# Dense experts on TensorE in the place of gathered ones, in a two-block network on one core

**Profiler page.** How to read it: one execution, slowest core, us unless ns; L and a number is a source line. 1 busy time by engine, 2 the same in 40 slices (tenths; PEclk the granted TensorE clock), 3 DMA queues, 4 the chain that set the end, 5 groups by cost and what they waited for, 6 DMA issues and landing times. The chain is left out here.

```text
span 2714.2 us, 29086 instructions
## 1 busy us (share of the span) xinstructions
PE 2403.0 (89%) x10699; PEld 1562.3 (58%) x10699; DVE 1922.2 (71%) x4112; ACT 627.8 (23%) x1798; POOL 683.8 (25%) x698
## 2 busy tenths in 40 slices
PE   7999999999999999999998878877978789877776
PEld 6974559947984689588554424634536445432222
DVE  5886648777787577835788876677887868864444
ACT  2001211001001210000233333332333433332222
POOL 1110101000100011000353444344444444443332
PEclk9999999999999999999999999988999889999999
DMA  9885936865884298684899999999999999999997
GB/s 384 339 331 200 362 124 265 334 236 201 314 330 168 99 340 328 254 325 189 356 422 421 421 421 419 421 403 416 417 418 420 420 412 411 421 398 421 422 421 325
DMA packets 120532, 931.73 MB, mean 343 GB/s; under 512 B 15133, under 2 KB 16565, under 8 KB 20422
## 3 DMA queue, kind: packets, MB, share of 16 engines
q0 software_dynamic: 94032, 670.65, 61.0%
q1 hardware_dynamic: 26358, 259.23, 23.9%
HBM read 928.74 MB, written 1.09 MB: 343 GB/s over the span
## 5 line engine op out<-in xcount | busy, mean ns | idle before, releaser
L1464 PE MATMUL psF<-ring,p_diag 128*128 128x512 f32 x1792 | 866.7, 628 | 242.3 <-ACT p_diag L1924 242.3
L2894 DVE SCALAR_TENSOR_TENSOR ring<-ring,h 128x1024 f32<-128x1024 f32 x512 | 621.2, 1224 | 346.5 <-DMA ring<-in_peer_uv_dram,lamt 343.5
L751 POOL DMA_INDIRECT ring<-in_peer_uv_dram,lamt x512 | 591.0, 1154 | 964.5 <-PE psF L1464 760.0
L1464 PEld LDWEIGHTS psF<-ring,p_diag 128*128 128x128 f32 x1792 | 337.5, 198 | 701.2 <-ACT p_diag L1924 358.5
L1063 PE MATMUL psR<-hT,ring 128*128 128x256 f32 x1280 | 282.9, 379 | 0.0
L1063 PEld LDWEIGHTS psR<-hT,ring 128*128 128x128 f32 x1280 | 240.1, 190 | 31.0
L1915 ACT ACTIVATE small<-small 128x2 f32<-128x2 f32 x255 | 51.8, 203 | 820.1 <-DVE ring L2894 819.9
L579 POOL DMA_DIRECT2D mring<-in_mod_t_dram x80 | 42.9, 536 | 494.6 <-DVE mring L2193 494.6
L1924 ACT ACTIVATE p_diag<-ident,small 128x128 f32<-128x128 f32 x446 | 158.2, 395 | 8.3
L1918 ACT ACTIVATE small<-small,gout 128x1 f32<-128x1 f32 x510 | 122.3, 287 | 8.4
L579 POOL DMA_DIRECT2D M<-in_mod_t_dram x40 | 21.3, 533 | 401.1 <-DVE M L2193 371.2
(11 more groups left out here) (414 smaller groups left out, 3273.9 us busy)
## 6 DMA issues: line engine op xcount, KB each, us to landing
ring<-in_gu_t_dram SPq DMA_DIRECT2D x44, 2048.0 KB, 11.7
mring<-in_mod_t_dram POOLq DMA_DIRECT2D x80, 1024.0 KB, 7.2
M<-in_mod_t_dram POOLq DMA_DIRECT2D x40, 1024.0 KB, 7.8
ring<-in_down_t_dram SPq DMA_DIRECT2D x20, 2048.0 KB, 10.2
mring<-in_tail_w_dram SPq DMA_DIRECT2D x40, 1024.0 KB, 9.4
ring<-in_conv_in_t_dram SPq DMA_DIRECT2D x12, 2048.0 KB, 8.4
ring<-in_gla_in_t_dram SPq DMA_DIRECT2D x6, 2048.0 KB, 9.5
ring<-in_out_t_dram SPq DMA_DIRECT2D x6, 2048.0 KB, 8.6
```

Of the source, the lines that this page charges most:

```text
L751: pool.indirect_dma_start(out=pair(n % PAIRS), out_offset=None, in_=rows, in_offset=bass.IndirectOffsetOnAxis(ap=s_idx[:, c:c + 1], axis=0 ...
L1464: ins = pe.matmul(psF[:, b, f * HALF:(f + 1) * HALF], p_diag[:, n % PAIRS, :], row_v(n % PAIRS)[:, f * HALF:(f + 1) * HALF], start=(i == 0 ...
L2894: dve.scalar_tensor_tensor(row_u(c), row_u(c), 1.0, h[:, b, :], ALU.mult, ALU.mult, accum_out=p_dots[:, c:c + 1]).then_inc(dot_done, 1)
```

**Starting point.**

| what | value |
|---|---|
| time, median of three runs | 2718.53 us (2716.65 to 2719.03) |
| span of the profiled execution (its own time) | 2714.2 us |
| PE busy | 2403.0 us, 89% |
| VectorE (DVE) busy | 1922.2 us, 71% |
| ScalarE (ACT) busy | 627.8 us, 23% |
| GpSimd (POOL) busy | 683.8 us, 25% |
| mean granted TensorE clock | 0.972 of 2.4 GHz |
| read from HBM | 928.74 MB, 343 GB/s over the span |
| moved by the queue of the gathers (software_dynamic) | 670.65 MB |

**Computes.**

```
def peer_ffn(h, w_q, sub_keys, u, v):          # u, v: 16384 x 1024 in each of the two layers
    def chunk(xc):                             # 128 tokens
        q = (xc @ w_q).reshape(128, 8, 2, 128)
        s = einsum('thpd,pnd->thpn', q, sub_keys)      # 8 heads, two halves, 128 keys each
        sv, si = top_k(s, 16)
        cand_s = sv[:, :, 0, :, None] + sv[:, :, 1, None, :]
        cand_i = si[:, :, 0, :, None] * 128 + si[:, :, 1, None, :]
        top_s, pos = top_k(cand_s, 16)                 # 16 experts of each head, 128 of a token
        idx = take_along_axis(cand_i, pos)
        g = softmax(top_s)
        act = gelu(einsum('td,thkd->thk', xc, u[idx]))
        return einsum('thk,thkd->td', g * act, v[idx])
...
for i in range(2):
    h = x * scale + shift
    f = short_conv_mixer(h, ...) if i == 0 else diff_attention(h, ...)
    x = layer_norm(ALPHA * x + gate * f, ...)
    h = x * scale + shift
    x = layer_norm(ALPHA * x + gate * peer_ffn(h, ...), ...)
```

**Patch.** The gathers go, and with them the slots, the dot products on VectorE and the diagonals. In their place every one of the 16,384 experts of a layer is computed for all 256 tokens. The weights, laid out on the host as 64 pairs of tiles for u and 64 for v (1 MB each), stream through four homes. TensorE makes 64 pairs of psR banks from u (16 matmuls of 256 columns each), ScalarE stores the gelu of the first 28 pairs in SBUF. VectorE makes all choices of a layer in one row meanwhile. Then come 32 groups of eight tokens: VectorE builds for each token a one-hot matrix of its 128 first keys, weighted by g, and one of its second keys; one matmul of 128 columns for each token turns the two into a 128 by 128 table of weights in PSUM, four tokens interleaved; VectorE multiplies the part that belongs to finished tiles by those tiles, and ScalarE copies the part of the later tiles into their place, where the pairs 28 to 63, made by TensorE between the groups, are multiplied by it. Last, 512 matmuls of 512 columns take the tiles and v to the sum of each block. Queries, attention and layer norms of layer 1, which ran beside rows before, now stand between the two layers of experts, for both token blocks together.

```diff
--- before.py
+++ after.py
-GROUP = 2
-STEPS = NSLOT // GROUP
+TILES = NK
+TILE_PAIRS = TILES // 2
+FIRST_PAIRS = 28
+CHOSEN_PAIR = 14
+GROUP = 8
+GROUPS = T // GROUP
+UV_HOMES = 4
+AHEAD = 3
+def pairs_at(g):
+    return FIRST_PAIRS + g * (TILE_PAIRS - FIRST_PAIRS) // GROUPS
...
+    tiles = big[:, 0:TILES * T].rearrange("p (j t) -> p j t", t=T)
+    uv_home = [mring_second, pdiag_brow[:], M_flat[:, 0:2048], h[:].rearrange("p b n -> p (b n)")]
+    slots_of = [M_flat[:, 2048 + 2048 * i:4096 + 2048 * i].rearrange("p (t s n) -> p t s n", t=GROUP, s=2) for i in range(2)]
...
+    def group_banks(g):
+        return psF[:, g % 2, :].rearrange("p (h j t) -> p h j t", h=2, t=4)
+    def group_tiles(g):
+        return tiles[:, :, g * GROUP:(g + 1) * GROUP].rearrange("p j (h t) -> p h j t", h=2)
...
+        def load_uv(n):
+            if n >= UV_HOMES:
+                uv_done(n - UV_HOMES)
+            sp.dma_start(uv_home[n % UV_HOMES], a["uv_t"][n // (2 * TILE_PAIRS), n % (2 * TILE_PAIRS)])\
+                .then_inc(uv_loaded[n % UV_HOMES], 16)
...
-    def pool_gathers(pool):
...
-            pool.indirect_dma_start(
-                out=pair(n % PAIRS), out_offset=None, in_=rows,
-                in_offset=bass.IndirectOffsetOnAxis(ap=s_idx[:, c:c + 1], axis=0),
-            ).then_inc(pair_loaded[n % PAIRS], 16)
...
-        def rows(phase, g):
...
-                pe.wait_ge(diag_ready, by_tensor(n + 1))
-                for f in range(2):
-                    ins = pe.matmul(psF[:, b, f * HALF:(f + 1) * HALF], p_diag[:, n % PAIRS, :],
-                                    row_v(n % PAIRS)[:, f * HALF:(f + 1) * HALF],
-                                    start=(i == 0), stop=(i == NSLOT - 1), skip_group_check=True)
-                ins.then_inc(v_used, 1)
...
+        def tile_pair(p, c):
+            w = have_uv().rearrange("p (s k n) -> p s k n", s=2, k=KD)
+            ps = psR[:, c % 4, :]
+            if 4 <= c < FIRST_PAIRS + 4:
+                pe.wait_ge(tile_stored, FIRST_PAIRS * p + c - 3)
+            elif c >= 4:
+                pe.wait_ge(tile_mixed, (TILE_PAIRS - FIRST_PAIRS) * p + c - FIRST_PAIRS - 3)
+            for s in range(2):
                 for k in range(KD):
+                    ins = pe.matmul(ps[:, s * T:(s + 1) * T], w[:, s, k, :], hT[:, k, :], start=(k == 0), stop=(k == KD - 1))
+            ins.then_inc(tile_full, 1)
+            uv_taken.next()
+        def turn_chosen(p, b):
+            pe.wait_ge(chosen_ready, TB * p + b + 1)
+            for i, v in enumerate((c_first, c_second, c_gate)):
+                ins = pe.transpose(psF[:, b, i * P:(i + 1) * P], v[:, b, :], ident[:])
+            ins.then_inc(chosen_full, 1)
+        def group(p, g):
+            pe.wait_ge(slots_built, GROUPS * p + g + 1)
+            if g < 2:
+                pe.wait_ge(chosen_stored, TB * p + g + 1)
+            else:
+                pe.wait_ge(group_stored, GROUPS * p + g - 1)
+            slots = slots_of[g % 2]
+            for t in range(GROUP):
+                ins = pe.matmul(group_banks(g)[:, t // 4, :, t % 4], slots[:, t, 0, :], slots[:, t, 1, :], start=True, stop=True)
+            ins.then_inc(group_full, 1)
+        def value_pair(p, c, blocks, last):
+            w = uv_home[(2 * TILE_PAIRS * p + TILE_PAIRS + c) % UV_HOMES].rearrange("p (s n) -> p s n", s=2)
+            for s in range(2):
+                j = 2 * c + s
+                for b in blocks:
+                    for f in range(2):
+                        ins = pe.matmul(psF[:, b, f * HALF:(f + 1) * HALF], tiles[:, j, b * P:(b + 1) * P],
+                                        w[:, s, f * HALF:(f + 1) * HALF], start=(j == 0), stop=(j == TILES - 1),
+                                        skip_group_check=True)
+            if last:
+                ins.then_inc(value_used, 1)
+            return ins
+        def experts(p):
+            for c in range(FIRST_PAIRS):
+                if c == CHOSEN_PAIR:
+                    turn_chosen(p, 0)
+                tile_pair(p, c)
+            turn_chosen(p, 1)
+            for g in range(GROUPS):
+                group(p, g)
+                for c in range(pairs_at(g), pairs_at(g + 1)):
+                    tile_pair(p, c)
+            pe.wait_ge(tile_stored, FIRST_PAIRS * (p + 1))
+            pe.wait_ge(group_stored, GROUPS * (p + 1))
+            for c in range(TILE_PAIRS):
+                if c >= FIRST_PAIRS:
+                    pe.wait_ge(tile_mixed, (TILE_PAIRS - FIRST_PAIRS) * p + c - FIRST_PAIRS + 1)
+                have_uv()
+                uv_taken.next()
+                if c < TILE_PAIRS - 3:
+                    value_pair(p, c, range(TB), True)
+                if c == 2:
+                    pe.wait_ge(tile_mixed, (TILE_PAIRS - FIRST_PAIRS) * (p + 1))
+                    late_row(row_second, late_col(10 if p else 8, 2))
+                if c == 6:
+                    pe.wait_ge(gate_copied, 2 * p + 1)
+                    if p:
+                        late_row(row_first, ln_col[:, 2, 0, :])
+                        late_row(row_second, ln_col[:, 2, 1, :])
+                    else:
+                        late_row(row_second, ln_col[:, 0, 0, :])
+            for b in range(TB):
+                for c in range(TILE_PAIRS - 3, TILE_PAIRS):
+                    ins = value_pair(p, c, (b,), b == TB - 1 and c < TILE_PAIRS - 1)
+                ins.then_inc(experts_summed, 1)
...
         def tail():
...
-            for phase in range(4):
-                for g in range(0 if phase else FIRST_GROUPS, STEPS):
-                    rows(phase, g)
-                    next(beside[phase], None)
-                for _ in beside[phase]:
-                    pass
+            queries(0, 0, query_units(0, 0)[AHEAD + 1:])
+            turn_a(h, 1, "turn", 0, 1)
+            have_a("turn", 0, 1, 1)
+            queries(0, 1, query_units(0, 1))
+            pe.wait_ge(unit_stored, front_units)
+            pe.wait_ge(a_stored, a_units.n)
+            experts(0)
+            attend()
+            turn_a(seen, 0, "turn", 1, 0)
+            keys_a(1)
+            late_row(psF[:, 0, :], ln_col[:, 1, 1, :])
+            have_a("keys", 1)
+            queries(1, 0, query_units(1, 0))
+            turn_a(seen, 1, "turn", 1, 1)
+            have_a("turn", 1, 1, 1)
+            queries(1, 1, query_units(1, 1))
+            pe.wait_ge(a_stored, a_units.n)
+            pe.wait_ge(late_row_taken, 2 * TB)
+            experts(1)
         pe.wait_ge(const_ready, 1)
...
+        def tile_pair(p, c, done):
+            ps = psR[:, c % 4, :].rearrange("p (s t) -> p s t", s=2)
+            dst = tiles[:, 2 * c:2 * c + 2, :]
+            act.wait_ge(tile_full, TILE_PAIRS * p + c + 1)
+            if done < T:
+                ins = act.activation(dst[:, :, done:], ps[:, :, done:], ACT.Gelu)
+            if done:
+                act.activation(ps[:, :, 0:done], ps[:, :, 0:done], ACT.Gelu).then_inc(tile_gelu, 1)
+            else:
+                ins.then_inc(tile_stored, 1)
...
+        def store_chosen(p, b):
+            act.wait_ge(chosen_full, TB * p + b + 1)
+            act.activation(ijT[b], psF[:, b, 0:2 * P].rearrange("p (s t) -> p s t", s=2), ACT.Copy)
+            act.activation(gT[b], psF[:, b, 2 * P:3 * P], ACT.Copy).then_inc(chosen_stored, 1)
+        def group(p, g, j0):
+            act.wait_ge(group_mixed, GROUPS * p + g + 1)
+            act.activation(group_tiles(g)[:, :, j0:, :], group_banks(g)[:, :, j0:, :], ACT.Copy)\
+                .then_inc(group_stored, 1)
...
-        def rows(phase, g):
...
-        def rows(phase, g):
...
+        def build(p, g):
+            if g == 0:
+                dve.wait_ge(chosen_stored, TB * p + 1)
+            if g == GROUPS // 2:
+                dve.wait_ge(chosen_stored, TB * p + 2)
+            if g >= 2:
+                dve.wait_ge(group_full, GROUPS * p + g - 1)
+            b, first = divmod(g * GROUP, P)
+            tokens = slice(first, first + GROUP)
+            slots = slots_of[g % 2]
+            link(dve.tensor_tensor(slots, count.unsqueeze(1).unsqueeze(1).to_broadcast([P, GROUP, 2, P]),
+                                   ijT[b][:, :, tokens].rearrange("p s t -> p t s").unsqueeze(3).to_broadcast([P, GROUP, 2, P]),
+                                   ALU.is_equal))
+            dve.tensor_tensor(slots[:, :, 0, :], slots[:, :, 0, :], gT[b][:, tokens].unsqueeze(2).to_broadcast([P, GROUP, P]),
+                              ALU.mult).then_inc(slots_built, 1)
+        def mix_group(p, g, j0):
+            dve.wait_ge(group_full, GROUPS * p + g + 1)
+            part = group_tiles(g)[:, :, 0:j0, :]
+            dve.tensor_tensor(part, part, group_banks(g)[:, :, 0:j0, :], ALU.mult)\
+                .then_inc(group_mixed, 1)
+        def mix_pair(p, c, done):
+            dve.wait_ge(tile_gelu, (TILE_PAIRS - FIRST_PAIRS) * p + c - FIRST_PAIRS + 1)
+            part = tiles[:, 2 * c:2 * c + 2, 0:done]
```

(322 more changed lines are left out.)

863 lines of the change are left out of this document (263 added, 600 removed).

**Estimate beforehand.** The tail was taken as bound by DMA, moving to TensorE and VectorE after the change. Experts begin at 1,335 us, then layer 0 500, attention 120, norm and queries 45, layer 1 510, end 15: 2,525 us, range 2,440 to 2,640.

**After the run.** The edit cost 29.7% of the run time.

| | before | after |
|---|---|---|
| time, median of four runs each | 2717.59 us | 3524.14 us (3521.61 to 3525.34) |
| ratio | 1 | 1.297, 95% interval 1.295 to 1.299 |
| span of the profiled execution | 2714.2 us | 3523.6 us |
| PE busy | 2403.0 us, 89% | 3430.0 us, 97% |
| DVE busy | 1922.2 us, 71% | 1528.7 us, 43% |

The kernel is 806 us slower. The forecast was 2,525 us, faster than before, so it missed by 999 us and on the wrong side. These are the head and the last chain of the page after (part 4 gives shares of the span, by engine and by line).

What follows compares the result with a forecast made beforehand.

Steps and rivals of the forecast that it cites:

- until the experts begin: Start of the tail: without the early gathers, the experts of layer 0 begin near 1,335 us.
- experts of layer 0: Dense experts of the first layer: 500 us, from pairs 99, groups 176 and value matmuls 225, ending at 1,835 us.
- attention, norms and queries of layer 1: Between the two expert layers: attention, no longer hidden, 120 us, norm and queries 45; some 165 us back on the path.
- experts of layer 1: Dense experts of the second layer: 510 us, as choices start late.
- last norm and store: End of the kernel, after the experts of layer 1: 15 us.
- Bytes halved, DMA freed: Tail's transfers: 537 MB of gathers, 1,270 us, become 134 MB a layer, about 320 us; the limit moves to TensorE and VectorE.
- VectorE's 5.0 us a group: Each of 32 groups: 2.3 + 1.2 us building and 1.4 mixing on VectorE, TensorE also 5.0; coupled 5.5, 176 us a layer.
- The strongest way to the other side: In 64 groups: dear one-hot builds, interleaved PSUM writes and engines taking turns, 8.8 us a group, add 211 us; 2,736 us; slower 0.04.

**Why the prediction was wrong.**

**The main cause of the measured outcome.** The change turns a tail bound by DMA into one bound by TensorE's float32 arithmetic. Computing all 16,384 experts takes 939 us of TensorE for each layer, by the steps of the records of u, v and choices (442 + 440 + 57); the experts of layer 0 last 946 us, with TensorE busy for 943. With the upper two bytes of both operands of the u and v matmuls read as bfloat16, the kernel went from 3524.14 to 2461.43 us in one run, with the same transfers, choices, building, mixing and attention. That isolates the float32 arithmetic of the u and v matmuls as the cost: it is worth 1,063 us, more than the 806 us that the change lost.

**The step that failed.** The forecast took the price of a matmul as busy time divided by the count of the trace: 282.9/1280 = 0.22 us for 256 columns, 0.12 for 128, 0.44 for 512. Those are near right for a record (0.22, 0.11 and 0.43 us from start to start). It then multiplied by the matmuls written in the program, but each float32 matmul of these lines leaves two records, so a matmul took 0.43, 0.22 and 0.86 us, and a layer's 481 us of TensorE at the forecast's prices (225 + 225 + 31) became 943. Rows of the kernel before already showed it: its v line has 896 matmuls by its slots and 1,792 records on the page. With the v matmuls in bfloat16 the records of that stage fell to one a matmul, and the kernel took 3008.53 us.

How the miss divides over the terms of the sum (stage times read off the timeline after; the layers include their waits for choices):

| term | forecast, us | measured, us | miss, us |
|---|---|---|---|
| until the experts begin | 1,335 | 1,363 | +28 |
| experts of layer 0 | 500 | 946 | +446 |
| attention, norms and queries of layer 1 | 165 | 257 | +92 |
| experts of layer 1 | 510 | 947 | +437 |
| last norm and store | 15 | 10 | -5 |
| sum | 2,525 | 3,523 | +998 |

Within layer 0 the first 28 pairs took 194 us (99 were forecast), the groups 308 (176), the v matmuls 441 (225): each about twice. Before the experts begin TensorE is still making queries: from 1,316 us on it is busy for 45 of 47 us. Layer 1 took no longer than layer 0, though the forecast gave it 10 us more for late choices: TensorE waited 3.2 us for choices in either. Attention with its output projection took 181 us (120 were forecast), with TensorE busy for 150 at a granted clock of 0.91; the norm and the queries behind it took 76 (45), with TensorE busy for 70. The matmuls there and in the queries ahead of layer 0 are float32 as well, but no run changed them, so how much of the 28 and the 92 us is the same doubling is not shown.

**Bytes halved, DMA freed.** This held: the 537 MB of the gathers left their queue (670.65 MB before, 133.74 after), HBM reads fell from 928.74 to 641.43 MB, and DMA's share fell from 1.01 in the gathers to 0.34 to 0.49 in the three stages of the experts. The freed time was worth nothing, since TensorE had no time to use it.

**VectorE's 5.0 us a group.** The size was right: 150 us for 32 groups is 4.7 us. The limit was not: the forecast had TensorE at 5.0 as well, and it took 9.6. With half of the u matmuls left out the groups fell from 308 to 186 us while VectorE's work in them stayed; with the u and v matmuls in bfloat16 they fell to 147 us, of which VectorE was busy 144. The forecast's price of about 1.1 ns an element was below its rows, which give 1.20 at 1,024 elements and 1.35 at 512, but at the 2,048 elements of a build 1.12 ns was measured.

**The strongest way to the other side.** The forecast named dear one-hot builds and dear interleaved PSUM writes, with TensorE and VectorE taking turns, 211 us more. That is not how it came: with the tables written one behind the other instead of interleaved the kernel took 3523.62 us, the same; the build of 2,048 elements took 2,284 ns, near the 2.3 us assumed; and TensorE never took turns with VectorE in the groups, being busy in 307.59 of 307.60 us. The time ended on the other side by a term that the forecast had held for settled.

**Clock.** The granted clock is 0.99 to 1.00 of 2.4 GHz in the three stages of either layer, so it is no part of the loss in the experts.

**What to carry to other kernels.**

Before a count of the trace is divided into a busy time, set it against the number of instructions that the program issues on that line; where they differ by a factor, the price of one instruction is the step times that factor. A change from gathered to dense work trades bytes for arithmetic, so its first sum is the new arithmetic at the measured price for its type: here 939 us a layer in float32, against the some 640 us a layer that the bytes of the gathers take at 422 GB/s. With the u and v matmuls in bfloat16 the same dense form took 426 us in layer 0 and 398 in layer 1, and the kernel was 255 us faster than with gathers, so the type of the matmuls decided here which form is faster. The price is precision: u, v and what they are multiplied with are cut to their upper two bytes. Gathers of weights stored in bfloat16, with half of the bytes, were not tried.

**What the runs showed of the hardware.**

- A float32 matmul of 512 columns took 0.86 us in two records, a bfloat16 one 0.225 us in one, both at a granted clock of 1.00; at 256 columns 0.432 against 0.114 us. The factor is 3.8. These are steps from start to start; busy time over count is 2% above them for float32 at these widths, and 10% at 128 columns.
- Reading every second two-byte word of both operands, as these views do, still gave that rate. The Trainium skill, page TensorE: Matmul & The Clock Gate, section "Wait — 56ns, not 53.3ns?", gives a step of 215.7 ns for 512 columns at the full clock; the 225 ns here are 4% above it.
- Writing PSUM in steps of 16 bytes, four matmuls interleaved, took 126.4 us for 1,024 records against 127.6 us when written in order; reading the same tables on VectorE in order or with a stride of 128 elements took 1,188 and 1,190 ns for 992 elements.
